# Expert blocks of 32 tokens in four column groups of the array, instead of 64 tokens in two

**Trace summary.** The page is one execution under the profiler, slowest core; times in us unless marked ns, Lnnn a source line. Parts: engine busy times, 40 slices in busy tenths (PEclk is TensorE's granted clock), DMA queues, the critical chain, the costliest instruction groups (busy, mean ns, idle before and its releaser), DMA issues.

```text
span 1373.9 us, 17035 instructions
## 1 busy us (share of the span) xinstructions
PE 1250.8 (91%) x6206; PEld 550.2 (40%) x6207; DVE 467.8 (34%) x895; ACT 243.1 (18%) x402; POOL 117.9 (9%) x46
## 2 busy tenths in 40 slices
PE   3599999977999999889989999999999998999994
PEld 1367677863333333333233333333333333333331
DVE  1596787954222212222112212222222222122124
ACT  2121123113111111111111211211211111111112
POOL 0154333610000000000000000000000000000001
PEclk9899999995999999999999999999999999999997
DMA  9887955619679999999999996924999999899994
GB/s 314 257 309 246 358 201 203 227 55 419 247 301 417 417 417 418 419 418 418 419 386 375 417 416 282 418 96 197 411 417 418 418 419 417 336 419 417 417 417 179
DMA packets 111141, 472.33 MB, mean 344 GB/s; under 512 B 10736, under 2 KB 14448, under 8 KB 78224
## 3 DMA queue, kind: packets, MB, share of 16 engines
q1 hardware_dynamic: 108832, 469.03, 85.5%
q10 hardware_dynamic: 2288, 3.02, 0.8%
HBM read 470.98 MB, written 1.05 MB: 344 GB/s over the span
## 4 chain that ended last, share of the span: by engine, by line
PE 62%; DMA 20%; DVE 8%; SPq 4%; ACT 3%; issue 2%; POOL 0%; ACTq 0%; DVEq 0%
PE bank L1613 29%; DMA down<-in_w_down_dram 17%; PE bank L1567 15%; PE bank L1263 9%; PE bank L1579 2%; DVE gate_up_r L733 2%; SPq L362 2%; DVE mod_r L1162 1%; ACT mod L702 1%; PE bank L1558 1%; DVE front L1201 1%; ACT front_r L704 1%; DMA gate_up<-in_w_in_dram 1%; DMA gate_up<-in_w_ada_dram 1%; DMA gate_up<-in_w_o_b_dram 1%
## 5 line engine op out<-in xcount | busy, mean ns | idle before, releaser
L1613 PE MATMUL bank<-gate_up,mod 128*64 128x512 f32 x2368 | 528.5, 596 | 17.2 <-DMA gate_up<-in_w_gate_up_dram 8.1
L1613 PEld LDWEIGHTS bank<-gate_up,mod 128*64 128x64 f32 x2368 | 166.0, 137 | 333.9 <-issue 288.6
L1567 PE MATMUL bank<-down,mod 128*64 128x512 f32 x1216 | 272.0, 594 | 14.5 <-DMA down<-in_w_down_dram 14.5
L1190 DVE TENSOR_SCALAR front<-bank 128x512 f32<-128x512 f32 x37 | 25.7, 693 | 415.5 <-PE bank L1613 415.5
L1567 PEld LDWEIGHTS bank<-down,mod 128*64 128x64 f32 x1216 | 85.7, 137 | 194.1 <-issue 155.5
L1263 PE MATMUL bank<-gate_up_r 128*128 128x512 f32 (+1 forms) x544 | 137.7, 400 | 21.1 <-DVE gate_up_r L733 12.4
L708 ACT ACTIVATE front<-front 128x512 f32<-128x512 f32 x37 | 23.4, 632 | 565.6 <-DVE front L1190 565.6
L1263 PEld LDWEIGHTS bank<-gate_up_r 128*128 128x128 f32 x544 | 101.4, 194 | 49.9 <-issue 20.9
L327 POOL TENSOR_TENSOR gate_up_r<-gate_up,gate_up_r 128x2048 fp32r<-128x2048 f32 (+1 forms) x17 | 108.8, 6400 | 127.4 <-DVE gate_up_r L733 127.4
L1162 DVE TENSOR_TENSOR mod_r<-mod,front_r 128x512 fp32r<-128x512 f32 x38 | 26.3, 692 | 226.3 <-ACT front_r L704 226.3
L513 POOL TENSOR_TENSOR gate_up<-x_sb,gate_up 128x1024 f32<-128x1024 f32 x2 | 4.7, 2348 | 1048.9 <-DVE x_sb L1217 1048.9
(11 more groups left out here) (257 smaller groups left out, 840.3 us busy)
## 6 DMA issues: line engine op xcount, KB each, us to landing
gate_up<-in_w_gate_up_dram SPq DMA_DIRECT2D x128, 2048.0 KB, 23.0
down<-in_w_down_dram SPq DMA_DIRECT2D x128, 1024.0 KB, 16.1
gate_up<-in_w_ada_dram SPq DMA_DIRECT2D x12, 2048.0 KB, 9.0
gate_up<-in_w_in_dram SPq DMA_DIRECT2D x10, 2048.0 KB, 14.1
gate_up<-in_w_o_a_dram SPq DMA_DIRECT2D x2, 2048.0 KB, 7.8
gate_up<-in_w_o_b_dram SPq DMA_DIRECT2D x2, 2048.0 KB, 10.4
gate_up<-in_w_out_dram SPq DMA_DIRECT2D x2, 2048.0 KB, 7.8
gt<-in_b_in_dram SPq DMA_DIRECT2D x10, 256.0 KB, 12.6
```

Of the source, the lines that this page charges most:

```text
L1567: last = pe.matmul(banks[7][h * BM:(h + 1) * BM, :], hidT[:, k % 4, k // 4, :], down[:, k, h * HW:(h + 1) * HW], start=(k == 0), stop=(k = ...
L1613: last = pe.matmul(banks[4 + a][h * BM:(h + 1) * BM, :], xT[:, k % 4, k // 4, :], gate_up[s][:, k, a * FF + h * HW:a * FF + (h + 1) * HW], ...
```

**Starting point.**

| | before |
|---|---|
| median of 3 runs | 1373.98 us (1373.64 to 1376.62) |
| span of the profiled execution | 1373.9 us |
| PE busy | 1250.8 us (91%) |
| DMA queue of the weights | 469.03 MB, 85.5% of the 16 engines' span |
| GB/s in the slices with the weights streaming | 417 to 419 |
| GB/s in slices 25, 27 and 28 of 40 (34.3 us each) | 282, 96, 197 |
| clip of the gate half (L1190), once per block | x37 |
| last piece of the last down weights used from | 1342.0 us |
| last combine starts | 1358.1 us |

**Task.**

```python
def moe_ffn(h, w_router, b_router, w_gate_up, b_gate_up, w_down, b_down):   # h: 256 x 1024
    logits = h @ w_router + b_router
    top_v, top_e = lax.top_k(logits, TOP_K)          # 4 of 32
    gate = jax.nn.softmax(top_v, axis=-1)
    ...
    def expert_block(args):
        xblk, e = args
        gu = xblk @ w_gate_up[e] + b_gate_up[e]
        g = jnp.minimum(gu[:, :D_FF], SWIGLU_LIMIT)
        u = jnp.clip(gu[:, D_FF:], -SWIGLU_LIMIT, SWIGLU_LIMIT)
        hid = g * jax.nn.sigmoid(SWIGLU_ALPHA * g) * (u + 1.0)
        return hid @ w_down[e] + b_down[e]
    ...
# final: x = x + gt2 * y2;  return rms_norm(x, g_final)
```

**Modification.** BM becomes 32: an expert has as many blocks of 32 tokens as it needs, and four matmuls stand side by side in four column groups, each with a quarter (HW = 256) of the weight columns; gate and up of a quarter share one matmul of 512 columns and one bank. The down products of a block are computed in the same pass through the loop as its gate-up, so no block's down products trail behind. The queue asks for the down weights of expert e-1 ahead of the gate-up weights of expert e. The gate goes into `gT`, the stationary operand of combine, which works in plain f32 on the block's unsplit result: eight matmuls of 32 rows and 256 columns. VectorE and ScalarE handle 256 columns per operation where they had 512, and the passes that split the result are gone.

```diff
-BM = 64
-NH = P // BM
-HW = D // NH
+BM = 32
+NG = P // BM
+HW = D // NG
+KG = HW // P
...
         def load_down(eng, e, pieces):
             for i in range(4):
-                pieces_used(eng, "down_used", pieces, 4 + i)
+                pieces_used(eng, "down_used", pieces, i)
...
                     pieces = last_pieces(sp, bass.ds(p * 2 + (s - 2 + GMAX + 2 * E), 1))
+                    load_down(sp, p * 2 + (s - 1), pieces)
                     load_gate_up(sp, e, s, pieces)
-                    load_down(sp, p * 2 + (s - 1), pieces)
...
             with act.Fori(0, total) as g:
                 act.wait_ge(ev("g_ready"), g + 1)
                 act.activation(g_sig, g_cap, ACT.Sigmoid, scale=ALPHA).then_inc(ev("sig_ready"), 1)
-                result_out(g, g + 1)
+
                 act.wait_ge(ev("ht_done"), g + 1)
-                act.activation(hidT.rearrange("p i h n -> p (i h n)"), banks[7][:, :], ACT.Copy)\
+                act.activation(hidT.rearrange("p i q n -> p (i q n)"), banks[7][:, 0:KG * P], ACT.Copy)\
                    .then_inc(ev("hidT_ready"), 1)
+
                 act.wait_ge(ev("xt_done"), g + 2)
-                act.activation(xT.rearrange("p i h n -> p (i h n)"), banks[6][:, :], ACT.Copy)\
+                act.activation(xT.rearrange("p i q n -> p (i q n)"), banks[6][:, 0:KG * P], ACT.Copy)\
                    .then_inc(ev("xT_ready"), 1)
-            result_out(total, total)
+
+                act.wait_ge(ev("comb_done"), g + 1)
+                act.wait_ge(ev("down_used"), g * 4 + 4)
+                act.activation(y_sb, banks[7][:, 0:HW], ACT.Copy).then_inc(ev("y_ready"), 1)
...
+                dve.wait_ge(ev("comb_done"), g + 1)
                 dve.wait_ge(ev("gt_done"), g + 1)
-                dve.tensor_reduce(slot_gate, banks[5][:, 0:TILES * P], AX.X, ALU.max).then_inc(ev("slot_gate_ready"), 1)
-                dve.wait_ge(ev("slot_gate_ready"), g + 1)
-                dve.tensor_scalar(gT, banks[5][:, 0:TILES * P], 0.0, None, ALU.is_gt).then_inc(ev("gT_ready"), 1)
-            result_lower(total)
+                dve.tensor_copy(gT, banks[5][:, 0:TILES * P]).then_inc(ev("gT_ready"), 1)
...
+            def combine():
+
+                for t in range(TILES):
+                    for q in range(NG):
+                        rows = slice(q * BM, (q + 1) * BM)
+                        last = pe.matmul(banks[q][:, t * HW:(t + 1) * HW], gT[rows, t * P:(t + 1) * P], y_sb[rows, :],
+                                         start=False, stop=True, skip_group_check=True)
                 last.then_inc(ev("comb_done"), 1)
...
                         for k in range(KC):
                             if k % 2 == 0:
                                 pe.wait_ge(gu_in[s][k // 2], p * 16 + 16)
-                            for a in range(2):
-                                if k == 0 and a == 1:
-                                    pe.wait_ge(ev("gT_ready"), g + 1)
-                                for h in range(NH):
-                                    last = pe.matmul(banks[4 + a][h * BM:(h + 1) * BM, :], xT[:, k % 4, k // 4, :],
-                                                     gate_up[s][:, k, a * FF + h * HW:a * FF + (h + 1) * HW],
-                                                     start=(k == 0), stop=(k == KC - 1), skip_group_check=True)
+                            for q in range(NG):
+                                both = gate_up[s][:, k, :].rearrange("p (a n) -> p a n", a=2)[:, :, q * HW:(q + 1) * HW]
+                                last = pe.matmul(banks[4][q * BM:(q + 1) * BM, :], xT[:, k % KG, k // KG, :], both,
+                                                 start=(k == 0), stop=(k == KC - 1), skip_group_check=True)
...
-                        pe.wait_ge(ev("hidT_ready"), g + 1)
-                        loaded = pe.value_load(table[0:1, bass.ds(g + DOWN_AT, 1)], min_val=16, max_val=16 * E)
-                        times_down(loaded)
+                        pe.wait_ge(ev("y_ready"), g + 1)
+                        pe.wait_ge(ev("gT_ready"), g + 1)
+                        combine()
 
                         pe.wait_ge(ev("sel_ready"), g + 2)
                         gather()
 
-                        pe.wait_ge(ev("y_out"), g * 2 + 2)
+                        pe.wait_ge(ev("selg_ready"), g + 1)
+                        for t in range(TILES):
+                            last = pe.transpose(banks[5][:, t * P:(t + 1) * P], selg[:, t, :], ident[:, :])
+                        last.then_inc(ev("gt_done"), 1)
+
                         pe.wait_ge(ev("hid_ready"), g + 1)
-                        for i in range(4):
+                        for i in range(KG):
                             last = pe.transpose(banks[7][:, i * P:(i + 1) * P], hid[:, i * P:(i + 1) * P], ident[:, :])
                         last.then_inc(ev("ht_done"), 1)
                         pe.wait_ge(ev("xe_ready"), g + 2)
                         gather_T()
...
+                        pe.wait_ge(ev("hidT_ready"), g + 1)
+                        for k in range(KC):
+                            if k % 2 == 0:
+                                pe.wait_ge(dn_in[k // 2], p * 32 + (16 * s + 16))
+                            for q in range(NG):
+                                last = pe.matmul(banks[7][q * BM:(q + 1) * BM, 0:HW], hidT[:, k % KG, k // KG, :],
+                                                 down[:, k, q * HW:(q + 1) * HW],
+                                                 start=(k == 0), stop=(k == KC - 1), skip_group_check=True)
+                            if k % 2:
+                                last.then_inc(ev("down_used"), 1)
```

More of the change, by code:

```diff
@@ L35 @@
 EPS = 1e-5
-BM = 64
-NH = P // BM
-HW = D // NH
+BM = 32
+NG = P // BM
+HW = D // NG
+KG = HW // P
 QR = 32
 NQT = P // QR
-GMAX = 48
+GMAX = 64
 BIG = 12582912.0
@@ L119, in bass_hybrid_layer @@
             down_r = same_room.enter_context(nc.sbuf_tensor("down_r", [P, KC, D], F32R))
-            front_r = same_room.enter_context(nc.sbuf_tensor("front_r", [P, 4 * D], F32R))
-            mod_r = same_room.enter_context(nc.sbuf_tensor("mod_r", [P, 12, P], F32R))
         gate_up = [sb(f"gate_up{s}", [P, KC, 2 * FF]) for s in range(2)]
@@ L163, in bass_hybrid_layer @@
         g2bc = h2[:, 1, :]
-        exp_bias = sb("exp_bias", [P, HW])
+        exp_bias = sb("exp_bias", [P, FF // 2])
         kv = exp_bias[:, :].rearrange("p (t n) -> p t n", t=TILES)
@@ L170, in bass_hybrid_layer @@
         b_down_sb = mod[0:E, 0:8, :].rearrange("p a b -> p (a b)")
[L172 to L175, removed]
+        xT = mod[:, 8:10, :].rearrange("p i (q n) -> p i q n", q=NG)
+        hidT = mod[:, 10:12, :].rearrange("p i (q n) -> p i q n", q=NG)
         crep = sb("crep", [P, KC, QR])
@@ L193, in by_tile @@
             return ap.rearrange("p (t n) -> p t n", t=TILES)
-        iota_h = cut(P).rearrange("p (h j) -> p h j", h=NH)
+        iota_q = cut(P).rearrange("p (q j) -> p q j", q=NG)
         iota_g = cut(GMAX)
@@ L204, in bass_hybrid_layer @@
         xe = cut(HW)
-        slot_gate = cut(1)
-        gT = front_r[:, at[0]:at[0] + TILES * P]
-        cut(TILES * P)
+        gT = cut(TILES * P)
         slot_next, slot_now = cut(TILES), cut(TILES)
+        y_sb = cut(HW)
+        bias_parts = [exp_bias[:, :].bitcast(BF16), front[:, 4 * D - FF // 2:4 * D].bitcast(BF16)]
+        bias_rest = spare[:, 0:2048]
         router_at = at[0]
[L210 to L216, removed]
+        g_cap, g_sig, hid = cut(HW), cut(HW), cut(HW)
+        assert at[0] <= 4 * D - FF // 2
         at[0] = router_at
@@ L226, in bass_hybrid_layer @@
         ncol = cut(4)
-        assert at[0] <= 4 * D
-        table = sb("table", [1, 2 * GMAX + 3 * E + 4], I32)
-        DOWN_AT = GMAX + 3 * E + 1
+        assert at[0] <= 4 * D - FF // 2
+        table = sb("table", [1, GMAX + 3 * E + 4], I32)
         sm = sb("sm", [P, 320])
@@ L494, in _ @@
             pool.wait_ge(ev("h2_ready"), TILES)
-            pool.iota(iota_h, pattern=[[0, NH], [1, BM]], base=0, channel_multiplier=0,
+            pool.iota(iota_q, pattern=[[0, NG], [1, BM]], base=0, channel_multiplier=0,
                       allow_small_or_imprecise_dtypes=True).then_inc(ev("counters"), 1)
@@ L696, in _ @@
             total = act.value_load(table[0:1, GMAX + 3 * E:GMAX + 3 * E + 1], min_val=1, max_val=GMAX - 1)
[L698 to L704, removed]
             with act.Fori(0, total) as g:
@@ L1121, in gather_map @@
                 for t in range(TILES):
-                    last = dve.tensor_scalar(sel[:, t, :], iota_h[:, 0, :], slots[:, t:t + 1], None, ALU.is_equal)
+                    last = dve.tensor_scalar(sel[:, t, :], iota_q[:, 0, :], slots[:, t:t + 1], None, ALU.is_equal)
                 return last
             def bias_map(g):
-                return dve.tensor_scalar(onehot[0:3 * QR, :], iota_h[0:3 * QR, 0, :], 0.0,
+                return dve.tensor_scalar(onehot[0:3 * QR, :], iota_q[0:3 * QR, 0, :], 0.0,
```

(79 more changed lines are left out.)

**Forecast.** Weight streaming, 30.1 us per expert, was taken as the bound, with stalls at heavy experts. Loads from about 356 us, 913 us of weights, some 92 of stalls, 3 to the last combine and 15 of final norm: 1379 us, range 1345 to 1410.

**Effect.** Change in run time: +1.5%.

The changed kernel took 1397.09 us (median of 4 runs, 1396.19 to 1398.15) against 1375.07 us before (median of 4 runs, three of which are those of the table of before). The ratio is 1.0154, its 95% interval 1.0137 to 1.0171. It is 22 us slower, some 1.6%. The predicted 1379 us pointed the right way; 1397 us lies inside the range of 1345 to 1410 us.

A forecast was written before the change was run, and what follows sets the result against it.

The forecast's parts named there:

- DMA stalls of the experts with many tokens: Expert loop: three light stalls and a large one, 75 to 110 us, with some 92 us in the sum.
- A block costs 14 us, not 15.5: Expert loop: a block of 32 tokens was estimated at 15.5 us, where a block of 64 takes 26.6 us.
- The step from two to four column groups: Gate-up matmuls: four groups run side by side, 0.128 us per f32 record against 0.218 before.
- the rest: Within a block: combine, gather, transposes and their waits take some 4.5 us.
- The stall law: Heavy experts: n blocks stall the queue about 15.5(n-1) - 20 us; 11, 27, 42 or 58 for 3 to 6 blocks.
- the block counts: Heavy experts: three of 65 to 128 tokens get 3 or 4 blocks each, one over 128 gets 5 or 6.
- The 92 us: Term of the sum: DMA stalls at the heavy experts, from a range of 75 to 110 us.
- The term that was mis-sized is the end: After the weights: 3 us to the last combine, 17 before; a little more if the last expert has two blocks.
- the 17 us: Kernel before, its end: 17 us to the last combine, shortened to 3 because the trailing down products go.
- The start: Start of the expert loop: its loads begin from about 356 us.
- Light experts gained nothing: Light experts: shorter blocks are worth nothing, since 30.1 us of weights per expert stay.

**Why the prediction was right in direction and 18 us too low.**

The prediction forecast 1379 us, a small loss in DMA stalls of the experts with many tokens; 1397 us was measured, against 1375 us before.

**The main cause.** Both kernels are bound by the stream of expert weights, 30.1 us per expert at 418 GB/s. The first block of an expert is hidden behind it. Each later block keeps the weight buffers taken, and the queue has only 20 us of loading (the next gate-up weights) to do meanwhile. Four experts of these inputs have over 64 tokens (103, 73, 155 and 99). Their later blocks were 5 of 26.2 to 26.6 us, some 131 us, and became 12 of 13.96 us, 168 us. The DMA idle time around them went from 69.9 to 93.8 us. The start of the loop gave 11.5 us of that back, so the last load landed 12.1 us later, and behind it another 10.1 us were lost. That the later blocks carry the loss was shown three ways. With the tokens over 64 left out, the changed kernel took 1304.46 us and the kernel before 1305.92 us, so the loss vanished; the gain at the start and the loss at the end, which stay there, cancel but for 1 us. With the fourth block of the experts with 103 and 99 tokens left out, 10 of 1024 assignments, the kernel took 1368.83 us, 28 us less than with them. With 1.72 us of TensorE work added to each of the 50 blocks the time rose by 32.3 us, as for 19 blocks and not for 50 (86 us).

**A block costs 14 us, not 15.5.** The prediction put gate-up at 7 to 8 us, down at 3.5 and the rest at 4.5. The step from two to four column groups came out as forecast: 0.218 us per 512-column f32 record fell to 0.111 us. This is what the Trainium skill says ("TensorEngine Tiling (Array Packing)", Theoretical Speedup): up to 2x for 64 columns and 4x for 32; the trace agrees for the step from one to the other. Gate-up came to 7.2 us (910.94 to 918.14 us in the trace) and down to 3.5. What was estimated too high was the rest: combine, gather, transposes and waits were set at 4.5 us and take 3.3 us, from 904.18 us, where the combine starts, to 907.47 us, where the down products start after a wait of 0.15 us.

**The stall law held, the block counts were guessed low.** The forecast of an expert's stall with n blocks was block time times (n - 1) minus 20 us. With 13.96 us it gives 22, 8, 36 and 22 us for 4, 3, 5 and 4 blocks; measured were 24.1, 9.1, 37.2 and 23.4 us. The 92 us that stood in the sum came out (93.8 measured) by luck: they were the middle of 75 to 110 us, as much as 3, 3, 4 and 5 blocks of 15.5 us give (91), so a block 1.5 us too dear made up for one of the experts with 4 blocks counted as 3. With the real counts and 15.5 us the sum would have had 106. The law is worse for the kernel before: its experts with 73 and 155 tokens lie close together and a light block takes 26.2 of the 30.1 us, so TensorE makes up only 4 us per expert between them; they cost 57 us where the law gives 6 and 32. That this nearness is the cause is argued; no run moved them apart.

**The term that was mis-sized is the end.** The sum had 3 us from the last weights to the last combine, put the same stretch of the kernel before at 17 us, and said "a little more" if the last expert has two blocks. It has 44 tokens and so two blocks. Its last weights landed at 1364.2 us, the second block began at 1365.1 us and the last combine at 1379.75 us: 15.5 us in place of 3. And the 17 us go back, it seems, to the time of 1342.0 us, which is the last piece of expert 30's and not of the last one's. In the kernel before, the last weights landed at 1352.2 us and the last combine began at 1358.1 us, 5.9 us behind them. So the prediction counted 14 us as gained at the end, where 10 us were lost. This term accounts for nearly the whole miss: 1379 and 12.5 us there, 3 us more until the weights had landed (1364.2 us, where the sum had 1361) and 1 us more for the final norm are the 1396 us of the span. The start was right: the first load of the loop was forecast for 356 us and was issued at 354.08 us, and the idle time there fell by 11.5 us, as 14 us blocks release the first buffers sooner; with the gate-up weights asked for first it fell as well, by 13.4 us.

**Light experts gained nothing, as forecast.** Their block fell from 26 to 14 us and TensorE's waits for gate-up weights rose from 8 to 194 us. The granted clock fell from 1.00 to between 0.83 and 0.87 in those stretches, which means parts of them at the lower of its two levels, 1.2 GHz, after waits. The Trainium skill tells of this in "TensorE: Matmul & The Clock Gate", Part 1: the clock is halved when TensorE has been idle. By that rule some time might have been lost; the trace shows none, since the DMA ran at 418 GB/s through the same stretches, 840 us at a mean clock of 0.87 in the changed kernel with at most 64 tokens per expert.

**The order of the queue was a rival that fell.** With gate-up asked for first, as before the change, the changed kernel took 1477.37 us, 80 us more, so the new order isn't the loss. No run tried the kernel before with the new order, since its down products trail one block behind.

**What to carry to other kernels.**

When weights stream at full rate, a faster block is worth nothing where one block per expert was hidden already; count the blocks that are not hidden, and multiply those by their time. A smaller block also hides fewer tokens behind the first load: of 103 tokens, blocks of 64 left one block to pay (26 us), blocks of 32 left three (42 us), and even 73 tokens paid two of 14 us for one of 26, each time less the 20 us of the one load still open. Look up the real routing and the last expert's count, since both stood in this time with 14 us per block.

**What the runs showed that was not expected.**

Swapping two loads in one queue was worth 80 us, 5.7% of the time: with the gate-up weights asked for first the DMA idled 182 us in the loop, with the down weights first 105. In both orders the down weights are what the block uses last; what changed is whether they land ahead of the next expert's gate-up weights or behind them.

The DMA idle time of the kernel before around the expert with 155 tokens was larger, 45.5 us with three blocks of 64, than that of the changed kernel with five blocks of 32, 37.2 us, though two blocks of 26 us are less TensorE time than four of 14. It came two experts after the one with 73 tokens, whose stall TensorE had not made up; this reading is argued.
